# Split products with DMA-made low parts for the gated half and v of a hybrid encoder layer

## What was changed

The gated half (but for its first unit) and v become split products too. Raw weight tiles land in a ring of four places up to u, two in the gates and two others in the branches. For all of these up to the gates ScalarE now makes two passes over a raw tile: the negated high part into the place of the low one, and the high part. GpSimd then issues an accumulating DMA that adds the raw tile to it, which gives the low part; the raw tile's place is free when that DMA has landed. The branches keep GpSimd's subtraction. v's two halves of weights have places of their own. The products are ordered pass by pass, with the low weights last. VectorE scales all of h and makes its low parts before the convolution; it applies v's norm in two passes for each tile, all by itself. The squares go from GpSimd to ScalarE. w_s is loaded ahead of w_ada.

```diff
+        vH = [split_parts(f"vH{hf}", at, KT, BLK) for hf, at in enumerate((O_H, O_W))]
+        vL = [split_parts(f"vL{hf}", at, KT, BLK) for hf, at in enumerate((O_U, O_W + 4096))]
+        uH2, uL2 = split_parts("uH2", O_H, 2, KT, P), split_parts("uL2", O_H + 2048, 2, KT, P)
...
+        stage = sb("stage", [P, 2, D])
+        brow, mrow = (stage[0:2, n, :].rearrange("p (b n) -> p b n", b=2) for n in range(2))
...
-        V_ORDER = [(0, 0), (1, 0), None, (2, 0), (3, 0), (0, 1), (1, 1), (2, 1), (3, 1)]
-        V_BANK = [0, 1, 2, 4, 5, 0, 1, 2, 3]
+        NB = 12
+        V_BANK = [0, 1, 2, 3, 4, 5, 6, 7, 4, 5]
+        R_V, R_U, R_G, R_Y = 16, 24, 32, 48
+        def ring(r):
+            return r % 4 if r < R_G else r % 2 if r < R_Y else 2 + r % 2
+        def loaded(r):
+            return 16 * (r // 4 + 1 if r < R_G else 9 + (r % R_G if r < R_Y else r - R_Y) // 2)
+        def split_of(r):
+            return (gw_split[ring(r)], loaded(r) - 16 * (ring(r) < 2)) if r < R_Y else (gw_low, r - R_Y + 1)
+        def negated(r):
+            return 2 * (r - 2) + 1
+        def high(r):
+            return 2 * (r - 1) if r < R_Y else 2 * (R_Y - 2) + r - R_Y + 1
+        def raw(r):
+            if ring(r) < 2:
+                return stage[:, ring(r), :]
+            return mg if ring(r) == 2 else sqj if r < R_G else wsT[:, :, :].rearrange("p h t -> p (h t)")
+        def parts(r):
+            flat = "p a b -> p (a b)"
+            if R_V <= r < R_U:
+                hf, k = divmod(2 * (r - R_V), KT)
+                return vH[hf][:, k:k + 2, :].rearrange(flat), vL[hf][:, k:k + 2, :].rearrange(flat)
+            h, l = (uH2, uL2) if R_U <= r < R_U + 2 else (wH2[r // 2 % 2], wL2[r // 2 % 2])
+            return h[:, r % 2].rearrange(flat), l[:, r % 2].rearrange(flat)
+        def parts_free(r):
+            if r < 6:
+                return 2 if r < 4 else 1
+            if R_V <= r < R_U + 6:
+                return None if r < R_V + 4 else U_V if r < R_U else U_V + 1 if r < R_U + 2 else U_V + 2
+            return (r // 2 + U_A if r < R_V else (r - R_U) // 2 + U_U) - 1
...
+            sp.dma_start(wsR, a["w_s"][0].rearrange("h t s -> t h s")).then_inc(ws_in, 16)
...
-            def unit_load(n, cols, src=w_in):
-                sp.wait_ge(w_used, n - 1 if n >= U_A + 2 else n - 3)
+                    sp.dma_start(W[n % 2][:, 4 * m:4 * m + 4, :], src[:, 4 * m:4 * m + 4, col0:col0 + BLK]).then_inc(w_full[n - U_O], 16)
+            def raw_load(r, src):
+                if r == 2:
+                    sp.wait_ge(x_sq, TT)
+                elif 4 <= r < 6:
+                    sp.wait_ge(w_used, U_A + 1)
+                elif 6 <= r < R_Y or r >= R_Y + 2:
+                    last = r - (4 if r < R_G + 2 else 2)
+                    sp.wait_ge(gw_parts, high(last))
+                    sp.wait_ge(*split_of(last))
+                n = src.shape[2]
+                sp.dma_start(raw(r).rearrange("p (k n) -> p k n", n=n), src).then_inc(gw_full[ring(r)], 16)
+            def tile_load(r, col0, src=w_in):
+                raw_load(r, src[:, :, col0:col0 + P])
+            for n in range(KT):
+                tile_load(2 * n, n * P)
+                tile_load(2 * n + 1, D + n * P)
+            for hf in range(2):
+                for k in range(4):
+                    raw_load(R_V + 4 * hf + k, w_in[:, 2 * k:2 * k + 2, 3 * D + hf * BLK:3 * D + (hf + 1) * BLK])
+            for j in range(KT):
+                tile_load(R_U + j, 2 * D + j * P)
+            for j in range(NGATE):
+                tile_load(R_G + j, 5 * D + j * P if j < KT else 4 * D + (j - KT) * P)
+            def branch_load(q):
                 for m in range(2):
-                    sp.dma_start(WP[n % 2][:, m], src[:, :, cols[m]:cols[m] + P]).then_inc(w_full[n % 2], 16)
-            for n in range(KT):
-                unit_load(U_A + n, (n * P, D + n * P))
-            for n in range(2):
-                half_load(U_V + n, w_in, 3 * D + n * BLK)
-            for n in range(4):
-                unit_load(U_U + n, [2 * D + (2 * n + m) * P for m in range(2)])
-            for n in range(8):
-                c0 = 5 * D if n < 4 else 4 * D
-                unit_load(U_G + n, [c0 + (2 * (n % 4) + m) * P for m in range(2)])
-            def branch_load(q):
-                unit_load(U_YB + q, [(2 * (q % 4) + m) * P for m in range(2)], w_b if q < 4 else w_a)
+                    tile_load(R_Y + 2 * q + m, (2 * (q % 4) + m) * P, w_b if q < 4 else w_a)
...
-            def product(bank, tile_w, act, first=False):
+            def product(bank, tile_w, act):
                 for k in range(KT):
-                    if first:
-                        pe.wait_ge(h_odd if k % 2 else h_even, 2 * (k // 2 + 1))
+                    pe.wait_ge(h_turned, 2 * (k + 1))
                     for h in range(2):
...
-            def product_split(bank, w_high, w_low, act_high, act_low, split=None):
+            def one_pass(bank, w, act, first, last, waits=()):
                 for k in range(KT):
-                    if split is not None:
-                        pe.wait_ge(y_split, split + k + 1)
-                    for n, (w, part) in enumerate(((w_high, act_high), (w_high, act_low), (w_low, act_high))):
-                        for h in range(2):
-                            last = pe.matmul(PS[:, bank + h, 0:H], w[:, k, :], part[:, k, h * H:(h + 1) * H],
-                                             start=(k == 0 and n == 0), stop=(k == KT - 1 and n == 2))
-                return last
-            for n in range(KT):
+                    for name, n in waits:
+                        if n[k]:
+                            pe.wait_ge(name, n[k])
+                    for h in range(2):
+                        ins = pe.matmul(PS[:, bank + h, 0:H], w[:, k, :], act[:, k, h * H:(h + 1) * H],
+                                        start=(first and k == 0), stop=(last and k == KT - 1))
+                return ins
+            def product_split(bank, r, act_high, act_low):
+                w_high, w_low = (part.rearrange("p (k n) -> p k n", n=P) for part in parts(r))
+                pe.wait_ge(gw_parts, high(r))
+                one_pass(bank, w_high, act_high, True, False)
+                one_pass(bank, w_high, act_low, False, False)
+                pe.wait_ge(*split_of(r))
+                return one_pass(bank, w_low, act_high, False, True)
+            for m in range(2):
+                pe.wait_ge(gw_full[m], loaded(m))
+                last = product(2 * m, raw(m).rearrange("p (k n) -> p k n", n=P), hT)
+            last.then_inc(w_used, 1)
+            pe.wait_ge(g_high, KT)
+            pe.wait_ge(g_split, KT)
+            for n in range(1, KT):
                 b = n % 2
-                full(pe, U_A + n)
                 pe.wait_ge(act_drained, Q_A + n - 1)
                 for m in range(2):
-                    last = product(4 * b + 2 * m, WP[b][:, m], hT, first=(n == 0))
+                    last = product_split(4 * b + 2 * m, 2 * n + m, gH, gL)
                 last.then_inc(w_used, 1)
             def histories(first):
@@ -639,45 +710,40 @@
                     last = pe.transpose(PS[0:HIST, 6 + j // 4, (j % 4) * P:(j % 4 + 1) * P], aF[:, j, first:first + HIST], ident[:, :])
                 last.then_inc(hist_ps, 1)
-            pe.wait_ge(act_drained, Q_A + 8)
-            full(pe, U_V)
+            pe.wait_ge(act_drained, Q_A + 7)
             pe.wait_ge(bias_split, 3)
-            for g, (what, bank) in enumerate(zip(V_ORDER, V_BANK)):
-                if g == 2:
-                    full(pe, U_V + 1)
-                    for hf in range(2):
-                        pe.matmul(PS[NSAMPLE * hf:NSAMPLE * (hf + 1), bank + hf, :], onesB[:, 0:NSAMPLE], b3[:, hf * 512:(hf + 1) * 512],
-                                  start=True, stop=False)
+            for g in range(2 * TT):
+                hf, t = divmod(g, TT)
+                if g == 4:
+                    pe.wait_ge(act_drained, Q_A + 8)
+                if g >= 8:
+                    pe.wait_ge(v_gelu, g - 3)
+                w, r0 = WIDTH[t], R_V + 4 * hf
+                out = PS[0:w, V_BANK[g], :]
+                pe.matmul(out, onesB[:, 0:w], b3[:, hf * 512:(hf + 1) * 512], start=True, stop=False)
+                for n, (act, vW) in enumerate(((gH, vH), (gL, vH), (gH, vL))):
                     for k in range(KT):
-                        for hf in range(2):
-                            last = pe.matmul(PS[NSAMPLE * hf:NSAMPLE * (hf + 1), bank + hf, :], hT[:, k, NPROMPT:T], W[hf][:, k, :],
-                                             start=False, stop=(k == KT - 1))
-                else:
-                    t, hf = what
-                    if g >= 5:
-                        pe.wait_ge(v_gelu, g - 4)
-                    pe.matmul(PS[:, bank, :], onesB[:, :], b3[:, hf * 512:(hf + 1) * 512], start=True, stop=False)
-                    for k in range(KT):
```

(205 more changed lines are left out.)

70 lines of the change are left out of this document (30 added, 40 removed).

## The program it belongs to

```python
z = h @ w_in + b_in                       # w_in: 1024 x 6144
a  = glu(z[..., :2048])                   # "the gated half": 16 column tiles
u, v = split(gelu(z[..., 2048:4096]))
gates = sigmoid(z[..., 4096:])
a = silu(layer_norm(depthwise_causal_conv(concat(hist, a), conv_w, conv_b)))   # 31 taps
v = layer_norm(v, v_ln_g, v_ln_b)
y_a = a @ w_a
y_b = (u * spatial_mix(w_s, v)) @ w_b
merged = gates[..., :1024] * y_a + gates[..., 1024:] * y_b
x = x + g1 * (merged @ w_o)               # then the mixture of experts, unchanged
```

## The kernel as it stood

| what | value |
|---|---|
| profiled execution, its span | 955.79, 954.0 |
| TensorE: gated half | 44.92 to 163.9 |
| TensorE: v | 165.6 to 229.8 |
| TensorE: u, and then gates with the mixing | 230.45 to 416.4 |
| TensorE: branches begin | 420.65 |
| VectorE: convolution | 77.6 to 276.4 |
| VectorE: low parts of u's weights, of h | 9.4, 5.2 busy |
| ScalarE: one pass over a 128x1024 weight tile | 1.05 |
| GpSimd: one subtraction of such a tile | 2.58 |
| TensorE busy and granted clock, 200 to 278 | 76.18 of 78, 1.00 |
| the same, 278 to 300 | 18.29 of 22, 0.93 |
| the same, 300 to 323 | 18.39 of 23, 0.80 |
| the same, 352 to 398 | 40.45 of 46, 0.93 |
| the same, 398 to 422 | 18.10 of 24, 0.88 |
| DMA engines busy, 60 to 450 | under half in each stretch |

### Profiler output for the unedited kernel

How to read it: one execution, slowest core, us unless ns; L and a number is a source line. 1 busy time by engine, 2 the same in 40 slices (tenths; PEclk the granted TensorE clock), 3 DMA queues, 4 the chain that set the end, 5 groups by cost and what they waited for, 6 DMA issues and landing times. The chain is left out here.

```text
span 954.0 us, 12040 instructions
## 1 busy us (share of the span) xinstructions
PE 842.4 (88%) x4966; PEld 610.9 (64%) x4966; DVE 510.9 (54%) x756; ACT 190.1 (20%) x283; POOL 166.0 (17%) x156
## 2 busy tenths in 40 slices
PE   3599999999998898969999999948899999787776
PEld 1388887346998798969878844545466666354432
DVE  2327999999999625351465534474233332212235
ACT  3211121002225111570121002211211111101003
POOL 1000000000027435341322100001122222121110
PEclk9799999999998898979999999957999999999888
DMA  9733133111332113354999776163999999999935
GB/s 338 256 115 84 49 89 109 69 44 45 89 89 55 50 47 86 85 173 125 326 308 327 266 268 271 45 269 134 406 418 409 411 413 417 392 366 412 363 107 232
DMA packets 109591, 204.16 MB, mean 214 GB/s; under 512 B 9548, under 2 KB 68276, under 8 KB 100318
## 3 DMA queue, kind: packets, MB, share of 16 engines
q1 hardware_dynamic: 91184, 159.36, 46.9%
q10 hardware_dynamic: 12830, 34.93, 9.5%
q0 software_dynamic: 5520, 9.06, 2.6%
HBM read 199.49 MB, written 14.84 MB: 225 GB/s over the span
## 5 line engine op out<-in xcount | busy, mean ns | idle before, releaser
L1296 DVE SCALAR_TENSOR_TENSOR arena<-arena,VT 128x574 f32<-128x574 f32 x240 | 175.1, 806 | 0.0
L865 PE MATMUL PS<-arena 128*64 128x256 f32 (+1 forms) x1056 | 146.8, 407 | 24.1 <-issue 21.8
L865 PEld LDWEIGHTS PS<-arena 128*64 128x64 f32 (+1 forms) x1056 | 104.3, 156 | 62.1 <-issue 35.7
L1731 POOL TENSOR_TENSOR wL<-arena,wH 128x1024 fp32r<-128x1024 f32 x32 | 81.9, 2582 | 353.7 <-ACT wH L1003 353.6
L558 PE MATMUL PS<-arena 128*128 128x272 f32 x512 | 119.0, 396 | 1.6 <-DVE arena L1258 1.6
L558 PEld LDWEIGHTS PS<-arena 128*128 128x128 f32 x512 | 98.2, 192 | 22.3 <-issue 1.8
L624 PE MATMUL PS<-gH,wH 128*128 128x272 f32 x384 | 83.0, 299 | 9.1 <-POOL wL L1731 5.5
L624 PE MATMUL PS<-gL,wH 128*128 128x272 f32 x384 | 81.8, 295 | 0.0
L624 PE MATMUL PS<-gH,wL 128*128 128x272 f32 x384 | 81.6, 294 | 0.0
L1450 DVE TENSOR_TENSOR arena<-PS,arena 128x256 f32<-128x256 f32 x19 | 8.1, 424 | 121.7 <-ACT arena L1121 121.7
L885 PE MATMUL PS<-arena 128*64 128x512 f32 (+1 forms) x264 | 69.1, 597 | 3.0 <-issue 1.6
(11 more groups left out here) (285 smaller groups left out, 993.2 us busy)
## 6 DMA issues: line engine op xcount, KB each, us to landing
arena<-w_gate SPq DMA_DIRECT2D x32, 1024.0 KB, 11.2
arena<-w_up SPq DMA_DIRECT2D x32, 1024.0 KB, 16.6
arena<-w_down ACTq DMA_DIRECT2D x28, 1024.0 KB, 16.8
arena<-w_in SPq DMA_DIRECT2D x40, 512.0 KB, 5.2
arena<-w_ada SPq DMA_DIRECT2D x8, 1024.0 KB, 18.0
vecs<-w_ada SPq DMA_DIRECT2D x4, 2048.0 KB, 10.0
arena<-w_ada SPq DMA_DIRECT2D x4, 2048.0 KB, 9.4
arena<-x_prompt SPq DMA_DIRECT2D x8, 512.0 KB, 8.2
```

Source lines behind the costliest of these rows:

```text
L865: last = pe.matmul(PS[h * rows:(h + 1) * rows, 2, n * DE:(n + 1) * DE], hG[:, b, k * SLOTS + h * rows:k * SLOTS + (h + 1) * rows], buf[r / ...
L1296: dve.scalar_tensor_tensor(out=total, in0=src, scalar=tap, in1=total, op0=ALU.mult, op1=ALU.add).then_inc(conv_step, 1)
L1731: pool.tensor_tensor(wL2[q % 2][:, m], WP[q % 2][:, m], wH2[q % 2][:, m], ALU.subtract).then_inc(gw_split, 1)
```

## Forecast, written ahead of the run

TensorE was taken as the bound from 45 us to the branches, with short waits for VectorE and ScalarE after 278 us. Sum: 956 - 19 - 8 - 4 - 8 - 2 + 5 = 920 us, range 904 to 942 us.

## Timing with the edit

The kernel now needs 5.2% less time.

The changed kernel took 905.63 us, median of four runs (905.0 to 910.11), against 956.24 us before: a ratio of 0.9481, 95% interval 0.9452 to 0.9509, or 50.6 us less. The profiled execution of the changed kernel is the slowest of its four, 910.11 us with a span of 908.3 us, so its trace shows 45.7 us of the 50.6; where the other 4.9 us lie is not known.

A forecast was written before the change was run, and what follows sets the result against it.

The forecast's parts named there:

- The gated half: Gated half on TensorE: split tiles cost 6.05 us instead of 7.44 us in fp32; fourteen tiles at 1.39 us, 19 us gained.
- v: v's products on TensorE: 64 us with the bias becomes an estimated 57 us when split, 8 us less.
- The start: Start of TensorE's gated half: loading w_s early gains about 4 us of the 6.3 us that TensorE waited.
- VectorE's lead: VectorE's convolution: starts about 7 us earlier, loses 5.2 us for h and 9.4 us for u's weights, ends 21 us sooner.
- The waits behind u: TensorE's waits at 278 to 323 us, with the clock at 0.80 to 0.93: should shrink by some 8 us.
- only two places for the gates' raw weights: Gates: with two places, a place's turnaround is just at the 12.1 us of a unit and may cost 5 us.
- The wait ahead of the branches: TensorE's wait of 4.1 us just before the branches: should shrink by 2 us.
- The accumulating DMA: Low parts: accumulation estimated at 6 to 8 us, after load 5.2 us and ScalarE's pass 1.05 us; four places fit 12.1 us.
- The strongest case for the other side: Accumulation of 14 us or more: eight gate units over 20 us each, gated half waits, near 990 us; slower given 0.10.

## Review

### Why the prediction was right in its direction, and where its steps missed

**Main cause.** The 50.6 us have two causes of about equal weight on TensorE, and a smaller one. The split products shortened the gated half and v by 14.4 and 6.6 us, 21.0 us in the traces. VectorE's shorter and earlier work behind the convolution took waits, and the slower clock behind them, off the stretch from u to the branches, 1.7 us in u and 16.8 us behind it. The third is the start, 6.8 us earlier, for w_s is loaded ahead of w_ada; with that load put back alone the kernel took 913.6 us, 8.0 us more.

The first two are not independent. With the gated half and v both put back to fp32 products and all else of the change kept, the kernel took 935.4 us against 905.6 us, 29.7 us more. In the traces TensorE then left v 33.9 us later and began the branches 28.0 us later: 6 us of what the split gains are given back, because VectorE's work behind the convolution becomes the later of the two and TensorE waits 4.44 us for it. The 29.7 us overstate the split, since in that kernel TensorE also waited 8.5 us for a low part that it didn't multiply, and v's ten fp32 groups took 6.4 us more than the nine groups of the kernel before. Less these, an estimate from the traces, the split as against the fp32 forms of the kernel before is worth about 15 us (the same comes from 21.0 less 6), and the rest of the change about 36 us. Most of that rest can be seen by itself in the kernel with both put back: from the start of u to the branches it took 165.6 us, where the kernel before took 190.2.

**The gated half: right, over-sized.** The forecast was 14 tiles at 1.39 us, 19 us. A tile did cost 6.01 us instead of 7.44, which makes 20 us. But the first split unit (two tiles) took 18.8 us instead of 12.0, since its first low part landed late (a wait of 3.67 us) and the next passes ran slowly. On the other side a wait of 1.7 us ahead of v is gone. The stage gained 14.4 us.

**v: right, slightly over-sized.** Forecast 57 us for the split, 8 us gained; measured 58.3 us and 6.6 us. In the changed kernel the alternative is dearer than it was before: v in fp32 with the sample's two halves in groups of their own takes 71 us, not the 64.8 us of before, so putting v alone back cost 12.7 us.

**The start: right, under-sized.** Forecast about 4 us of the 6.3 us wait for w_s; the gated half began 6.8 us earlier, and 5.7 us of it went when the load was put back.

**VectorE's lead: right in kind.** Forecast was a convolution that starts 7 us and ends 21 us sooner; it started 3.5 us and ended 17.6 us sooner. What the forecast had no number for came behind it: from the end of the convolution to the centred sums VectorE took 32.6 us instead of 43.6. About 7 us of that is v's norm and 4 us the adding of the convolution's tiles, whose first operation had taken 2.83 us beside GpSimd's subtractions and takes 0.76 us without them. So the mixing could start earlier than the forecast allowed.

**The waits behind u: right in kind, mis-sized most.** The forecast was 8 us for the waits and the clock together, 2 us ahead of the branches, and 5 us lost to having only two places for the gates' raw weights: 5 us net. Measured, the stretch from the first gate to the branches shrank by 16.8 us. Its idle time went from 19.8 to 10.3 us and its busy time from 120.6 to 113.3 us. Idle time and clock were each nearly as large as the one term that was to hold both. Two kernels show that these waits hang on VectorE being the later one. With TensorE made the later one (both stages in fp32) it worked from 160 to 396 us without a gap at a clock of 1.00. With 15.8 us of operations given back to VectorE behind the convolution, the wait at 275 us grew from 4.44 to 20.94 us and the kernel took 926.3 us, 20.6 us more. What this doesn't separate is how much of the 16.8 us is owed to the gates moved ahead of the mixing, how much to VectorE's shorter list, and how much to GpSimd no longer subtracting beside it; no run changed one of these alone.

**The wait ahead of the branches** was forecast to shrink by 2 us from 4.14 us; it is 5.81 us now. This step missed.

**The accumulating DMA: right, its price too high.** Its landing was put at 6 to 8 us, with no row behind the figure; it took 5.9 us in the largest group, 5.3 to 8.0 us in the others. Having two places only for the gates' raw weights cost nothing that shows: TensorE never waited for a low part of a gate, so the 5 us charged for it didn't come. The strongest case for the other side, an accumulation of 14 us or more, didn't occur. It did occur for the alternative: with GpSimd subtracting instead, the kernel took 983.5 us, 77.9 us more, and TensorE stood 74 us for low parts. The split of these stages thus pays only because the low parts are made where VectorE's convolution doesn't hold them.

Against the forecast the gated half gave 5 us less, v 1 us less, the start 3 us more, u 2 us more and the waits 12 us more. The first four nearly cancel, so in the trace the waits are why the change gave 45.7 us and not the 36 us of the forecast; the other 5 us lie between the profiled execution and the median. So 920 us was forecast and 905.6 us came, near the fast end of the range, and that the first four terms cancel is luck.

### What to carry to other kernels

When a product is moved to a faster form, price the engine beside it too: here the change also took 14.6 us of work out of VectorE's convolution, and 15.8 us given back to VectorE cost 20.6 us. Count each wait on TensorE with the slower clock behind it; here 9.5 us of idle time came with 7.3 us of slower products. When a part of a change is put back to see its worth, compare the stage with the same stage before as well: the 29.7 us above held 15 us that the kernel before never paid. And before giving GpSimd elementwise work, look at what VectorE runs meanwhile: beside a long series of VectorE operations with two SBUF inputs, subtractions of 2.6 us were held for up to 41 us, while a DMA with an add went through.

### What the runs showed of the hardware that was not expected

A GpSimd subtraction of two SBUF tensors was held for 39.17 us, against 2.6 us by itself, while VectorE ran scalar_tensor_tensor operations with two SBUF inputs back to back, each 0.73 us; it did not slip in between two of them and ended 2.8 us after the series had. Three more were held for 41.05, 36.22 and 20.79 us. All four began in the midst of VectorE's series after GpSimd had stood for 6.5 us or more. Six subtractions that followed each other closely weren't held: they took 2.4 to 2.9 us each, and VectorE got one operation done in about the time of each, six in 17.33 us, 2.9 us each instead of 0.73. So it was in the kernel before, where such GpSimd operations ran beside v's norm: 3.29 us instead of 1.23 us for one operation. The Trainium skill, "SBUF — State Buffer", section "Who interferes with whom", says that a VectorE instruction with two SBUF inputs contends with a GpSimd instruction that reads SBUF. The trace agrees, and adds that the loser can be held across some 50 instructions (VectorE's count from 84.94 to 121.20 us). Why an engine is held in the one case and takes turns in the other isn't shown. GpSimd's issue of an accumulating DMA was not held: 0.85 to 0.87 us each, in the midst of the same convolution.

An fp32 group of v's products took 7.03 us whether 32 or 128 rows of tokens were loaded as weights, so in the changed kernel with v put back the sample's two groups cost as much as any other. In the kernel before they ran alternately, one half into the first 32 partitions of one bank and the other into the next 32 of another, and both together took the time of one:

```profile
180.12 7.03 PE L653 MATMUL PS<-arena 128*32 128x512 f32 x32
...
187.32 7.03 PE L661 MATMUL PS<-arena 128*128 128x512 f32 x16
```
